# Expert rows added to the residual on chip, block by block, in a hybrid decoder step on one core

## The chip, the cores and the metric

The kernel runs on one core of one Trainium2 chip. The time is the device time of one launch in microseconds (us). Three runs of the kernel before gave 1507.12 us as their median (1506.14 to 1514.86). Engines are named as the profile names them: PE (matrix products; PEld are its weight loads), DVE (vector), ACT (scalar), POOL (GpSimd) and SP, whose queue issues most transfers. A name with q (SPq, PEldq) is that engine's sequencer.

## What is computed

One decoder layer in float32 for 336 token rows (272 of a prompt with its meta tokens, 64 of eight running sequences): state-space and attention branches are merged, and a mixture of experts follows. The change lies in that last part:

```python
topl, topi = lax.top_k(el_sel, 2)                       # two of 32 experts per token
topw = jax.nn.softmax(topl, axis=-1) * wgrp[:, None]
hb = jax.nn.silu(xb @ w_gate[e]) * (xb @ w_up[e])       # 1024 -> 512
y  = (hb @ w_down[e]) * wr[:, None]                     # 512 -> 1024, one row per (token, expert)
h  = h + segment_sum(y, row_tok)                        # each token adds its two rows
y_prompt = rmsnorm(hp, final_norm_g)[:, 16:]; y_sample = rmsnorm(hs, final_norm_g)
```

## The kernel before, in words

Phases follow one another, each in a block of its own that all engines enter and leave together: setup, state-space mixer, attention, merge, routing (`route_phase`), experts (`moe_phase`, L1564), final norm (`final_phase`, L1715).

**Slots and blocks.** Every (token, expert) pair gets a slot. Expert e owns block e with 32 slots; pairs beyond 32 of an expert go to one of up to 20 spare blocks, numbered from 32 on. How many blocks there are is known only at run time (`blocks_of`, L1585). In this trace it is 33: there are 33 loads of down weights.

**One block** (`body` on each engine). PE gathers the 32 rows with a selection matrix (`gather_rows`, L1686, 12 matmuls), one block ahead. `gate_up` (L1696) is 32 matmuls, four at a time in four column strips of the array. ACT computes tanh (L1624), DVE forms the hidden rows and transposes them (L1664 to L1669), then transposes the next block's gathered rows (L1659) and builds a later block's selection matrix (`pick`, L1649 to L1655). PE multiplies by the down weights (L1705, 16 matmuls), ACT copies the result out of PSUM (L1627, `y_block`) and issues four transfers that write it to `expert_rows` in HBM (L1630). The trace counts two records for each float32 matmul.

**Weights.** A block needs 6.29 MB: gate, up and down, 2 MB each (L1550, L1556). Three sets of buffers rotate. SP issues gate and up of block b when gate_up of block b-3 is done, and down of block b when down of block b-3 is done.

**Order.** `each_block` (L1587) is a loop over blocks 0 to 29 in groups of six, and then a loop over groups of six up to block 53 in which each block sits in an `If` (L1595). Every engine runs through the untaken `If`s by itself.

**After the blocks.** `final_phase` gathers each token's two rows from HBM by six indirect transfers of POOL (L1745). DVE multiplies them with the two weights and adds them to the residual `xtok` (L1766 to L1771), 128, 128 and 80 rows at a time. ACT sums the squares (L1758), POOL takes the power -1/2 (L1750, L1752), DVE scales (L1775), SP sends the output. An early write (L897) in the attention phase sets the spare blocks' rows in HBM to zero.

## Time and profile before

| | |
|---|---|
| runs, median (lowest to highest) | 1507.12 us (1506.14 to 1514.86) |
| span of the profiled execution | 1502.6 us, 4.5 us under the median of the runs |
| PE / DVE / ACT / POOL busy | 77% / 31% / 16% / 14% of the span |
| mean granted PE clock | 0.877 of 2.4 GHz |
| bytes moved | 315.69 MB, mean 210 GB/s |
| expert stage, from its block's start to its end | 987.0 to 1473.7 us |

The span runs from the first to the last recorded instruction of one execution. Busy shares are means over stages with different limits, so the expert stage is read by itself: what PE waits for in it, what the transfers carry, and what lies between its last weights and the end.

### The profile page before, as it was taken

Reading aid. Unit: us, or ns where it says so; the run is one execution under the profiler, and the core shown is the slowest. Engines: PE = TensorE matmul, PEld = TensorE weight load, DVE = VectorE, ACT = ScalarE, POOL = GpSimd, SP = SyncE. Lnnn points to the kernel's source line nnn. Section 1 sums busy time; section 2 is a strip of 40 time slices with the busy share of each in tenths; the row PEclk is TensorE's granted clock in tenths of the full one; section 3 lists DMA queues with packets and bytes.
Section 4 is the critical chain, followed back from the end, with each engine's and each line's share of the span. In section 5 each row is a group of like instructions: output and inputs, shape, how many; then the busy total and the mean of one; then the engine's idle time right before and its main releaser. Section 6 shows DMA issues by size and latency. Waiting matters only on the chain. (4 is left out here: it accounts for less than half of the span.)

```text
span 1502.6 us, 22749 instructions
## 1 busy us (share of the span) xinstructions
PE 1150.9 (77%) x7953; PEld 729.8 (49%) x7953; DVE 464.5 (31%) x1117; ACT 234.5 (16%) x646; POOL 207.2 (14%) x402
## 2 busy tenths in 40 slices
PE   5899999999995898877899999666565656565650
PEld 3666667666763455554566664443232333232320
DVE  2235654656455574333000001331111111111113
ACT  1132233223322353222000000000000000000000
POOL 3033433344324111010000000000000000000003
PEclk9799999999997998999899999678887888787875
DMA  6033424332422226542965360299999999999963
GB/s 197 20 113 88 115 84 143 104 99 84 143 59 56 51 49 175 133 148 84 255 155 134 80 232 0 77 413 426 429 428 428 428 427 429 429 427 428 428 283 123
DMA packets 171882, 315.69 MB, mean 210 GB/s; under 512 B 22162, under 2 KB 153810, under 8 KB 159170
## 3 DMA queue, kind: packets, MB, share of 16 engines
q1 hardware_dynamic: 161842, 303.34, 56.1%
q0 software_dynamic: 2048, 6.95, 1.6%
q10 hardware_dynamic: 7952, 4.88, 1.1%
q8 instruction: 24, 0.39, 0.1%
q14 instruction: 16, 0.13, 0.0%
HBM read 296.02 MB, written 19.11 MB: 210 GB/s over the span
## 5 line engine op out<-in xcount | busy, mean ns | idle before, releaser
L1696 PE MATMUL ph<-w_gate_up,x_gathered 128*32 128x256 f32 x1408 | 121.8, 521 | 108.7 <-DMA w_gate_up<-in_w_exp_up 108.1
L669 PE MATMUL psg<-stretch 128*128 128x336 f32 x512 | 159.8, 477 | 11.3 <-DVE h_sample_out L647 9.6
L1696 PEld LDWEIGHTS ph<-w_gate_up,x_gathered 128*32 128x32 f32 x1408 | 60.5, 148 | 170.1 <-issue 98.1
L669 PEld LDWEIGHTS psg<-stretch 128*128 128x128 f32 x512 | 103.7, 204 | 69.2 <-DVE h_sample_out L647 15.4
L1664 DVE SCALAR_TENSOR_TENSOR h_gate<-h_tanh,ph 128x128 f32<-128x128 f32 x33 | 9.5, 287 | 387.3 <-ACT h_tanh L1624 387.3
L1696 PE MATMUL ph<-stretch,x_gathered 128*32 128x256 f32 x704 | 60.7, 519 | 57.9 <-DMA stretch<-in_w_exp_up 57.9
L584 DVE SCALAR_TENSOR_TENSOR x_conv<-x_padded,conv_wh,x_conv 128x360 f32<-128x360 f32 x96 | 56.9, 593 | 101.0 <-ACT x_conv L533 90.0
L678 PE MATMUL psg<-stretch 128*128 128x256 f32 (+1 forms) x384 | 84.5, 380 | 0.0
L1346 PE MATMUL psm<-stretch,w_merge 128*128 128x336 f32 x256 | 75.8, 455 | 6.9 <-DMA w_merge<-in_w_in 6.9
L1745 POOL DMA_INDIRECT y_expert<-expert_rows,slot_i x6 | 5.7, 958 | 505.8 <-PEq L1715 504.2
L678 PEld LDWEIGHTS psg<-stretch 128*128 128x128 f32 (+1 forms) x384 | 67.3, 177 | 14.5
L1351 PE MATMUL psm<-yT,w_merge 128*128 128x336 f32 x256 | 73.6, 446 | 0.0
L1696 PEld LDWEIGHTS ph<-stretch,x_gathered 128*32 128x32 f32 x704 | 31.1, 148 | 87.3 <-issue 75.9
L1705 PE MATMUL py<-w_down,h_t 128*32 128x256 f32 x1056 | 63.8, 382 | 11.7 <-DVE h_t L1669 11.7
L1346 PEld LDWEIGHTS psm<-stretch,w_merge 128*128 128x128 f32 x256 | 49.7, 194 | 31.6 <-issue 8.8
L1624 ACT ACTIVATE h_tanh<-ph 128x128 f32<-128x128 f32 x33 | 9.1, 277 | 352.5 <-PE ph L1696 352.5
L1308 DVE SCALAR_TENSOR_TENSOR mix_part<-gate_tanh,psm 128x336 f32<-128x336 f32 x16 | 7.3, 499 | 178.1 <-PE psm L1354 178.1
L1351 PEld LDWEIGHTS psm<-yT,w_merge 128*128 128x128 f32 x256 | 48.6, 190 | 23.7
L1686 PE MATMUL px<-yT,block_rows 128*32 128x256 f32 (+1 forms) x816 | 51.7, 387 | 10.0 <-DVE block_rows L1654 10.0
L1705 PEld LDWEIGHTS py<-w_down,h_t 128*32 128x32 f32 x1056 | 33.4, 109 | 42.2 <-DVE h_t L1669 15.1
L1093 PE MATMUL psa<-stretch,w_q 128*128 128x336 f32 x128 | 40.4, 471 | 14.0 <-DVE k_and_c L1002 12.6
L1362 PE MATMUL psm<-w_out_sb,stretch 128*128 128x512 f32 (+1 forms) x96 | 41.4, 593 | 1.8 <-DVE stretch L1313 1.8
(415 smaller groups left out, 1659.4 us busy)
## 6 DMA issues: line engine op xcount, KB each, us to landing
w_down<-in_w_exp_down SPq DMA_DIRECT2D x33, 2048.0 KB, 40.4
w_gate_up<-in_w_exp_gate SPq DMA_DIRECT2D x22, 2048.0 KB, 33.8
w_gate_up<-in_w_exp_up SPq DMA_DIRECT2D x22, 2048.0 KB, 38.4
stretch<-in_w_exp_gate SPq DMA_DIRECT2D x11, 2048.0 KB, 34.1
stretch<-in_w_exp_up SPq DMA_DIRECT2D x11, 2048.0 KB, 38.7
stretch<-in_w_in SPq DMA_DIRECT2D x16, 1024.0 KB, 5.3
stretch<-in_w_in SPq DMA_DIRECT2D x16, 512.0 KB, 7.5
h<-in_state_ssm SPq DMA_DIRECT2D x16, 512.0 KB, 4.8
```

The lines of the kernel that those rows point to most:

```text
L584: i = v.scalar_tensor_tensor(xc[:, m, :], xp[:, m, w:w + 360], S["conv_wh"][:, w, bass.ds(o, 1)], xc[:, m, :], ALU.mult, ALU.add)
L669: mm = pe.matmul(ps[m][:, 0:T], wg[:, k, P * m:P * m + P], S["xnT"][:, k, :], start=(k == 0), stop=(k == KT - 1))
L678: mm = pe.matmul(ps[4 + t // 2][0:r, 256 * (t % 2):256 * (t % 2) + 256], S["xnT"][:, k, COL[t]:COL[t] + r], wg[:, k, 512:768], start=(k == ...
L1093: mm = pe.matmul(ps[0][:, 0:T], wq[:, k, :, :], S["xnT"][:, k, :], start=(k == 0), stop=(k == KT - 1))
L1346: mm = pe.matmul(ps[4 * h + j][:, 0:T], wm[h][:, 8 * j + k, :], S["xnT"][:, k, :], start=(k == 0), stop=(k == KT - 1))
L1351: pe.matmul(ps[4 * h + 2][:, 0:T], wm[h][:, 16 + k, :], S["yT"][:, k, :], start=(k == 0), stop=(k == 15))
L1362: mm = pe.matmul(ps[2 * t + h][0:r, :], mixT[:, k, COL[t]:COL[t] + r], wo[:, k, 512 * h:512 * h + 512], start=(k == 0), stop=(k == KT - 1))
L1624: act.activation(th[:, :], ph[h][:, 0:P], ACT.Tanh, scale=0.5).then_inc(th_ok, 1)
L1664: v.scalar_tensor_tensor(hg[:, :], th[:, :], 1.0, ph[h][:, 0:P], ALU.add, ALU.mult)
L1686: mm = pe.matmul(px[h][32 * j:32 * j + 32, 0:256], sel[h][0:r, t, :], S["hn"][0:r, t, 256 * j:256 * j + 256], start=(t == 0), stop=(t == 2))
L1696: mm = pe.matmul(ph[h][32 * j:32 * j + 32, 0:256], xg[h][:, k, :], w_gu[w][:, :, k, P * j:P * j + P], start=(k == 0), stop=(k == KT - 1))
L1705: mm = pe.matmul(py[h][32 * j:32 * j + 32, 0:256], ht[:, k, :], w_dn[w][:, k, 256 * j:256 * j + 256], start=(k == 0), stop=(k == 3))
```

## The change

- The rows of a block are no longer written to HBM. DVE builds a matrix of weights (`weigh`): entry (slot, token) holds the token's routing weight if the token has that slot. PE multiplies it with the block's rows (`scatter`), in four row strips of the array, into four banks of PSUM, for tokens 0 to 255 first (`scatter(h, (0, 1))`, 8 matmuls), then for the last 80 (`scatter(h, (2,))`, 4 matmuls) into the columns that the first token tile has left. DVE adds both to `xtok` (`add_a`, two additions; `add_b`, one). The second scatter waits for `add_a` of the same block, and the next block's gate_up stands behind it in PE's order.
- In block 0, PE also spreads slots and weights of all tokens over the partitions (12 matmuls), from four copies that DVE makes, and DVE copies them out of PSUM.
- Blocks 0 to 5 and 24 to 31 are written out; 6 to 23 are a loop. Between 23 and 24 is a loop of 20 rounds with one `If` in each, which holds a spare block. The spare block's weights go to buffer set 2; SP loads them when block 23 is through its down product, and loads nothing further until all spare blocks are through theirs.
- The indirect gathers, `expert_rows`, its early zeroing, and `final_phase`'s own block go; the final norm stands at the end of the expert block, and its gains (`final_g`) are loaded at the start of that block.
- Semaphores of the setup are cleared by SP at the start of the mixer for use again.

```diff
-def load_gate_up(eng, A, S, h, e):
+def load_gate_up(eng, A, S, h, e, done):
...
-        def each_block(eng, nblk, body):
-
-            sure = NE // UNROLL
-            with eng.Fori(0, sure) as i:
-                for u in range(UNROLL):
-                    body(UNROLL * i + u, u, i)
-            with eng.Fori(sure, -(-NBLK // UNROLL)) as i:
-                for u in range(UNROLL):
-                    with eng.If(UNROLL * i + u < nblk):
-                        body(UNROLL * i + u, u, i)
+        def in_order(eng, nblk, body, spare):
+
+            for b in range(UNROLL):
+                body(b, b, 0)
+            with eng.Fori(1, MAIN // UNROLL) as i:
+                for u in range(UNROLL):
+                    body(UNROLL * i + u, u, i)
+            with eng.Fori(0, NOVER) as o:
+                with eng.If(o + NE < nblk):
+                    spare(o)
+            for b in range(MAIN, NE):
+                body(b, b % UNROLL, b // UNROLL)
 
         @block.sync
         def _(sp):
             nblk = blocks_of(sp)
+            sp.dma_start(fg[:, :], A["final_norm_g"].partition_broadcast(P)).then_inc(g_in, 16)
...
+            for b in range(3, MAIN + 2):
+                load(b)
+
+            sp.wait_ge(gu_ps, MAIN)
+            sp.wait_ge(y_ps, MAIN)
+            sp.sem_inc(o_y, 1)
+            with sp.Fori(0, NOVER) as o:
+                with sp.If(o + NE < nblk):
+                    e = sp.value_load(S["blk_e"][0:1, bass.ds(o, 1)], min_val=0, max_val=NE - 1)
+                    sp.wait_ge(o_y, o + 1)
+                    load_gate_up(sp, A, S, 2, e, o_gu_in)
+                    load_down(sp, A, S, 2, e, o_dn_in)
+            sp.wait_ge(o_y, sp.value_load(S["blk_e"][0:1, NOVER + 1:NOVER + 2], min_val=1, max_val=NOVER + 1))
+            for b in range(MAIN + 2, NE):
+                load(b)
...
-                for j in range(4):
-                    act.dma_start(ydram[bass.ds(BLK * b, BLK), j, :], yr[h][32 * j:32 * j + 32, :]
-                                  ).then_inc(y_sent[h], 16)
...
+            def weigh(to, row, done):
+
+                v.drain()
+                for j in range(2):
+                    v.scalar_tensor_tensor(sel2[:, j, :], sw_bc[:, j, :], row[:, 0:1], sw_bc[:, 2 + j, :],
+                                           ALU.is_equal, ALU.mult)
+                v.drain()
+                v.tensor_tensor(to, sel2[:, 0, :], sel2[:, 1, :], ALU.add).then_inc(done, 1)
+                v.tensor_scalar(row[:, :], row[:, :], float(BLK), None, ALU.add)
...
+            def add(t):
+                r, c = ROWS[t], 256 * (t % 2)
+                x = S["xtok"][0:r, t, :].rearrange("p (j d) -> p j d", j=4)
+                return v.tensor_tensor(x, x, sc[0:r, :, c:c + 256], ALU.add)
...
+            def scatter(h, tiles, done, by=None):
+
+                for t in tiles:
+                    r, c = ROWS[t], 256 * (t % 2)
+                    for j in range(4):
+                        q = slice(32 * j, 32 * j + 32)
+                        mm = pe.matmul(sc[0:r, j, c:c + 256], (wsel[h] if by is None else by)[q, COL[t]:COL[t] + r], yr[h][q, :],
+                                       start=True, stop=True)
+                mm.then_inc(done, 1)
...
+                down(h, w, y_ps)
+                pe.wait_ge(y_ev, b + 1)
+                pe.wait_ge(ws_ok, b + 1)
+                if not (static and b == 0):
+                    pe.wait_ge(eb_ok, b)
+                scatter(h, (0, 1), sa_ps)
+                pe.wait_ge(ea_ok, b + 1)
+                scatter(h, (2,), sb_ps)
...
-            v.memset(blank, 0.0)
```

## Rows read from the trace of the kernel before

**Rows 1.** The page's slices: GB/s moved in 40 equal slices of the span.
```profile
GB/s 197 20 113 88 115 84 143 104 99 84 143 59 56 51 49 175 133 148 84 255 155 134 80 232 0 77 413 426 429 428 428 428 427 429 429 427 428 428 283 123
```

**Rows 2.** Windows of the expert stage: length, engines' busy us, PE clock, DMA share, GB/s.
```profile
980.00:995.00 15.00, 4.92 (x44) 2.01 (x48) 7.71 (x29) 0.00 (x0) 0.00 (x0) 0.50 1.00 428
...
1385.00:1400.00 15.00, 9.03 (x120) 4.76 (x120) 2.00 (x7) 0.66 (x2) 0.00 (x0) 0.77 1.01 428
```

**Rows 3.** DMA issues: engine, count, KB each, median us from issue to landing.
```profile
w_down<-in_w_exp_down SPq DMA_DIRECT2D x33, 2048.0 KB, 40.4
...
expert_rows<-y_block ACTq DMA_DIRECT2D x132, 32.0 KB, 7.9
...
final_g<-in_final_norm_g SPq DMA_DIRECT2D x1, 512.0 KB, 3.3
```

**Rows 4.** Timeline of SP: start us, us, issues of gate weights for blocks 3, 7, 32.
```profile
998.81 0.33 SPq L1550 DMA_DIRECT2D w_gate_up<-in_w_exp_gate  x1
...
1033.86 0.33 SPq L1550 DMA_DIRECT2D w_gate_up<-in_w_exp_gate  x1
...
1409.38 0.35 SPq L1550 DMA_DIRECT2D stretch<-in_w_exp_gate  x1
```

**Rows 5.** Timeline of all engines, blocks 1 and 2, whose weights were early.
```profile
1002.25 3.66 PE L1696 MATMUL ph<-w_gate_up,x_gathered 128*32 128x256 f32 x64
...
1005.96 0.33 SPq L1550 DMA_DIRECT2D w_gate_up<-in_w_exp_gate  x1
...
1007.48 1.93 PE L1705 MATMUL py<-w_down,h_t 128*32 128x256 f32 x32 [0.27 <-DVE h_t L1669]
...
1009.47 0.33 SPq L1556 DMA_DIRECT2D w_down<-in_w_exp_down  x1
1009.48 0.39 ACT L1627 ACTIVATE y_block<-py 128x256 f32<-128x256 f32 x1 [3.23 <-PE py L1705]
...
1012.92 0.33 SPq L1550 DMA_DIRECT2D stretch<-in_w_exp_gate  x1
```

**Rows 6.** Timeline of PE: gate_up of blocks 26 and 32, behind a wait for weights.
```profile
1358.94 3.64 PE L1696 MATMUL ph<-stretch,x_gathered 128*32 128x256 f32 x32 [5.28 <-DMA stretch<-in_w_exp_up]
...
1448.92 6.54 PE L1696 MATMUL ph<-stretch,x_gathered 128*32 128x256 f32 x64 [5.78 <-DMA stretch<-in_w_exp_up]
```

**Rows 7.** Timeline of PE in the mixer: three matmuls that alternate between two row strips.
```profile
119.60 1.98 PE L753 MATMUL psg<-b_by_seq,x_wend 32*128 32x512 f32 x6
```

**Rows 8.** Groups on DVE: an addition that reads PSUM, and the zeroing memset's single instruction.
```profile
L647 DVE TENSOR_TENSOR h_sample_out<-h_sample_out,psg 128x512 f32<-128x512 f32 x32 | 20.6, 684 | 1.2
...
L996 DVE MEMSET stretch<- 128x1024 f32 x1 | 0.9, 912 | 0.2 <-issue 0.2
```

**Rows 9.** Lines L1595, L1593, L1564: PE's sequencer, ns min/median/max, first and last start.
```profile
L1595 PEldq COMPARE_BRANCH  x24: 67/215/3525, 1411.7 to 1473.0; - x24
...
L1593 PEldq COMPARE_BRANCH  x4: 83/218/232, 1465.4 to 1473.3; - x4
...
L1564 PEldq DRAIN  x1: 13/13/13, 1473.5 to 1473.5; - x1
```

**Rows 10.** Timeline from the last block's copy to the end of the span.
```profile
1459.33 0.38 ACT L1627 ACTIVATE y_block<-py 128x256 f32<-128x256 f32 x1 [3.53 <-PE py L1705]
...
1486.22 0.20 POOL L1750 TENSOR_SCALAR ss<-ss 128x1 f32<-128x1 f32 x1 [4.45 <-ACT xsq L1758]
...
1487.55 0.82 POOL L1752 TENSOR_TENSOR ss<-ss,mhalf 128x1 f32<-128x1 f32 x1 [1.13 <-issue]
...
1492.69 1.22 DVE L1771 TENSOR_TENSOR xtok<-xtok,y_expert 80x1024 f32<-80x1024 f32 x1
...
1497.05 0.55 POOL L1752 TENSOR_TENSOR ss<-ss,mhalf 80x1 f32<-80x1 f32 x1
```

**Rows 11.** Windows behind PE gaps of 2.43 and 3.32 us: PE busy, granted clock, DMA.
```profile
640.50:641.50 1.00, 0.92 (x8) 1.00 0.00 0
...
710.70:712.00 1.30, 0.63 (x7) 0.50 0.00 0
```

More of the change, by code:

```diff
@@ L59 @@
 UNROLL = 6
-SLOTS = -(-NBLK // UNROLL) * UNROLL * BLK
+MAIN = 24
 OVER_K = (T - 1) // BLK
@@ L426, in _ @@
             sp.sem_inc(states_sent, 48)
+            for s in S["past_sems"]:
+                sp.sem_clear(s)
             def load_h(g):
@@ L1272, in _ @@
                     load(2 * i + h, h)
[L1274 to L1275 removed]
+            load_gate_up(sp, A, S, 0, 0, S["gate_up_in"][0])
+            load_down(sp, A, S, 0, 0, S["down_in"][0])
         @block.gpsimd
@@ L1763, in _, with pick @@
         def _(v):
-            for t, r in enumerate(ROWS):
-                v.wait_ge(ye_in[min(t, 1)], 64 if t else 32)
-                v.tensor_scalar(ye[0:r, t, 0, :], ye[0:r, t, 0, :], S["topw"][0:r, t, 0:1], None, ALU.mult)
+            nblk = blocks_of(v)
+            v.tensor_copy(rel[:, :, :], S["slot"][:, :, :])
+            v.tensor_scalar(rel_o[:, :, :], S["slot"][:, :, :], -float(NE * BLK), None, ALU.add)
+            def pick(h, r_, done):
                 v.drain()
-                v.scalar_tensor_tensor(ye[0:r, t, 1, :], ye[0:r, t, 1, :], S["topw"][0:r, t, 1:2], ye[0:r, t, 0, :],
-                                       ALU.mult, ALU.add)
+                v.tensor_tensor(eq[:, :, :, :].rearrange("p t j c -> p (t j) c"),
+                                bc(S["iota"][:, :].unsqueeze(1), [P, 6, BLK]),
+                                bc(r_[:, :, :].rearrange("p t j -> p (t j)").unsqueeze(2), [P, 6, BLK]),
+                                ALU.is_equal)
@@ new lines, in gathered, with hidden @@
+            def gathered(h, ready, n, done):
+                v.wait_ge(ready, n)
+                v.transpose(xg[h][:, :, :], px[:, 0:256].rearrange("p (s k) -> p k s", k=KT)).then_inc(done, 1)
+            def hidden(h, done):
+                v.scalar_tensor_tensor(hg[:, :], th[:, :], 1.0, ph[h][:, 0:P], ALU.add, ALU.mult)
+                v.drain()
+                v.scalar_tensor_tensor(hrow[:, :], hg[:, :], 0.5, ph[h][:, P:2 * P], ALU.mult, ALU.mult)
+                v.drain()
+                v.transpose(ht[:, :, :], hrow[:, :].rearrange("p (s k) -> p k s", k=4)).then_inc(done, 1)
@@ new lines, in add, with add_a, add_b, body @@
+            def add(t):
+                r, c = ROWS[t], 256 * (t % 2)
+                x = S["xtok"][0:r, t, :].rearrange("p (j d) -> p j d", j=4)
+                return v.tensor_tensor(x, x, sc[0:r, :, c:c + 256], ALU.add)
+            def add_a(ready, n, done):
+                v.wait_ge(ready, n)
+                add(0)
+                add(1).then_inc(done, 1)
+            def add_b(ready, n, done):
+                v.wait_ge(ready, n)
+                add(2).then_inc(done, 1)
+            def body(b, u, i):
+                h = u % 2
+                static = isinstance(b, int)
+                v.wait_ge(th_ok, b + 1)
+                hidden(h, ht_ok)
+                if not (static and b == NE - 1):
+                    gathered(1 - h, xr_ps, b + 2, xt_ok)
+                if static and b == 0:
+                    v.wait_ge(bc_ps, 1)
+                    v.tensor_copy(sw_bc, sc[:, :, 0:T])
+                    v.drain()
+                    v.wait_ge(row_ok, 1)
+                    weigh(wsel[0], row_s, ws_ok)
+                if not (static and b >= NE - 2):
+                    pick(h, rel, sel_ok)
+                if not (static and b == NE - 1):
+                    weigh(wsel[1 - h], row_s, ws_ok)
+                    add_a(sa_ps, b + 1, ea_ok)
+                    add_b(sb_ps, b + 1, eb_ok)
@@ new lines, in spare @@
+            def spare(o):
+                pick(0, rel_o, o_sel)
+                weigh(wsel_o[:, :], row_so, o_sel)
+                gathered(1, o_xr, o + 1, o_xt)
+                v.wait_ge(o_th, o + 1)
+                hidden(0, o_ht)
+                add_a(o_sa, o + 1, o_ea)
+                add_b(o_sb, o + 1, o_eb)
+            pick(0, rel, sel_ok)
+            for q, src in enumerate((S["slot"], S["topw"])):
+                for j in range(2):
+                    v.tensor_copy(srep[:, q, j, :, :], bc(src[:, :, j:j + 1], [P, 3, P])).then_inc(rep_ok, 1)
@@ L1772, in _ @@
+            gathered(0, xr_ps, 1, xt_ok)
+            pick(1, rel, sel_ok)
+            in_order(v, nblk, body, spare)
+            v.wait_ge(sa_ps, NE)
+            add(0).then_inc(h_ok, 1)
+            add(1).then_inc(ea_ok, 1)
+            v.wait_ge(sb_ps, NE)
+            add(2).then_inc(h_ok, 1)
             v.wait_ge(g_in, 16)
```

279 lines of the change are left out of this document (129 added, 150 removed).

## The prediction

> **What bounds the kernel now.** I read the slices first [rows 1]: from the 27th slice on the chip moves 413 to 429 GB/s, slice after slice, and that is the expert stage. Finer windows [rows 2] show what sort of bound it is: 428 GB/s in 980 to 995 us, when only weights flow, and the same 428 in 1385 to 1400 us, when expert rows are written beside them. So the sum of all bytes is fixed, and what is not written could be read. The list of transfers [rows 3] gives those bytes: 6.29 MB of weights a block and four writes of 32 KB. SP's issues [rows 4] give the period: from block 4's gate_up to block 29's 375.5 us, 15.02 us a block for 25 blocks. 6.42 MB at 428 GB/s are 15.0 us: the weights set the pace, and PE waits 5 to 6 us for them in each block [rows 6].
>
> Blocks 1 and 2 show what PE needs when nothing is late: 6.96 us from one gate_up's end to the next [rows 5]. So PE has about 8 us to spare in a block, and the question is how much of them the change takes. Last, the end [rows 9, 10]: the last weights let gate_up start at 1448.92 [rows 6], ACT copies the last result at 1459.33, PE's sequencer reaches the block's end only at 1473.5, and the span ends at 1502.6: 53.7 us in which no weights are awaited.
>
> **The change, part by part.** I work forward from one point: gate_up of the 27th block in order, block 26 before and the spare block after. Before, it starts at 1358.94 [rows 6].
>
> *Writes gone.* 131 KB a block at 428 GB/s are 0.306 us. 25 blocks lie ahead of that point: -7.7 us. If the writes cost nothing beside the reads it would be 0; the equal sums of [rows 2] speak for the full price.
>
> *Block 0.* PE's 12 spreading matmuls (some 3 us), DVE's copy (1344 columns, about 1.5 by the 0.684 us for 512 [rows 8]), then `pick`, two `weigh` and the additions stand in a row before block 1's gate_up. I put its end 17 us behind block 0's, where [rows 5] against [rows 4] have 7.15. Block 4's loads wait for it, while block 3's, issued at 998.81, keep the transfers busy for 14.7 us and start about 2 us after issue. `final_g`'s 0.5 MB fills a short hole before that. Net +2.4 us, with ends 0 and 6.
>
> *The zeroing.* Its memset stands between others on DVE while PE waits for them: -0.9 us [rows 8]. Its 2.8 MB write, the setup's semaphores and the routing's one instruction fewer and one more lie beside longer waits of SP or weigh about the same: 0. If that cover were gone, about 1 us.
>
> So the spare block's gate_up starts at 1358.94 - 7.7 + 2.4 - 0.9 = 1352.7.
>
> *One block on PE after the change.* To the 6.96 us come: ACT's copy (0.39 us, 0.46 with wake-up [rows 5]); the first scatter; two additions of 128x1024 from PSUM, by [rows 8] 0.684 + 512 x 1.04 ns = 1.22 us each, 2.55 with the wake-ups; the second scatter. Are four row strips worked on at once? The nearest row is [rows 7]: three matmuls of 512 columns that alternate between two strips end after 1.98 us. Down products of 256 columns cost 0.43 us for four at once (1.93 us for four groups and a tail [rows 5]), so three of 512 one after another would take 2.6 us; two units and a tail are 1.98. So strips run together. I take 0.43 us for a group of four and 0.28 for the tail: 1.14 and 0.71 us. Sum 11.8, with four more waits and two changes of array shape 12.2 us, warm. `weigh` (three passes over 336 columns, 1.75 us) is done on DVE before the first scatter is.
>
> The Trainium skill ("TensorE: Matmul & The Clock Gate", part 3, "Measured speedup vs the span model") states 3.07 times for four row strips, not 4. By it a group would be 0.56 us, a block 0.4 us longer and the end 2.7 us later; no row here shows four strips.
>
> 12.2 is below 14.7, the period of weights alone, so in blocks 1 to 23 the additions are hidden by the weights, and an idle PE costs nothing there. What would lay them bare is any stop in the weights, and the change makes one.
>
> *The spare block.* Its weights come behind those of 24 and 25. PE, which has them in its order before block 24, waits. Behind the spare weights the queue is empty: block 26 needs the same buffers, and SP waits until the spare block's down product. From gate_up's start to ACT's copy the last block before took 10.4 us [rows 6, 10]: 1363.1. Then copy, scatter, two additions, scatter, third addition: 6.2 us: 1369.3.
>
> *The untaken rounds.* 19 of the loop's 20 `If`s are skipped, on PE too. Before, PE's rounds of six `If`s and one jump back go from the first such jump at 1465.4 to the fourth at 1473.3 [rows 9]: 7.9 us for 18 `If`s and 3 jumps, 0.44 us each if jumps back are free, 0.38 for either if they cost alike. After, each round has one of both: 0.44 to 1.0 us, taken 0.75, so 14.3 us: 1383.6. Before, these skips were paid once after the last block; now they are paid with six blocks of weights still to be loaded. Block 27's weights wait for block 24's gate_up, so they don't refill the gap, and the rest of the stage hangs on PE: 24 to 31 follow each other at PE's pace. By weights alone, block 31's gate_up would be due about 20 us before PE gets there.
>
> *Seven blocks to block 31's gate_up.* At 12.2 warm. But PE stands still for 2.6 us in each for the additions. Behind a gap of 2.43 us the granted clock was 1.00 (2.4 GHz), behind one of 3.32 it fell to 0.50 (1.2 GHz) after a us of work [rows 11]. A cold gate_up takes 6.54 us against 3.66 [rows 6, 5]. I take half of the blocks to pay half of that, 13.0 us, and the first one 2.9 more: 93.9 us: 1477.5.
>
> *The end.* 7.2 us to the down product, 0.46 + 1.14, then the additions: the third ends 13.5 us after gate_up's start. POOL has three tiles to treat, from 11.7 us on; one takes 2.15 us (1486.22 to 1488.37 [rows 10]), more beside DVE, say 2.9: done at 20.3. From POOL's last result at 1497.60 to the span's end are 5.0 us. So 25.3 us where 53.7 were: 1502.8 us.
>
> Against 1502.6 that is no change; with the 4.5 us by which the median of the runs lies above the span: **1507 us**. Gains of 36 us (the end 28.4, writes 7.7) go into the stop around the spare block and PE's pace behind it. By the bounds of pace (12.2 to 14.4: -5.6 to +9.8), skips (-5.9 to +4.8, one fetch of 3.5 us as in [rows 9] on top) and block 0, this case spans 1494 to 1525.
>
> **Rivals.**
>
> *Quick.* The stop is shorter: PE stays warm, the strips cost no extra waits (11.8 a block: -8.4), skips at the low end (-5.9), no loss in block 0 (-2.4): 1491 us. For it: PE's median jump is 0.215 us only [rows 9], and the first window of [rows 11]. Against: each is at its lower end.
>
> *Cold clock.* The gap at the additions lets the clock fall in every block. Then a block takes 12.2 + 2.9 and its scatters twice their time, some 16 us: 7 x 3 = +21 behind the spare block, and above the 14.7 of the weights, so that most of blocks 1 to 23 add a few tenths each: 1531 us. For it [rows 11], second window; against it, that a late PE has no wait for weights left, so only the shorter gap. The Trainium skill ("TensorE: Matmul & The Clock Gate", "HAM oscillation") states that idle gaps between bursts put the clock back to its low level again and again; by that rule this case would be the one.
>
> *Strips in turn.* If matmuls in four row strips run one after another, the first scatter takes 8 x 0.43, the second 4 x 0.43: +3.9 us, 16.1 a block. The place is PE's order between two gate_ups; it decides as soon as a block is longer than 14.7 us, for then PE sets the pace from block 1 on: the spare block starts 37 us later, seven blocks add 22 and the ends 8: 1573 us. Against it stands [rows 7], for two strips only.
>
> **How the numbers follow.** Forecast 0.40, quick 0.32, cold 0.16, in turn 0.09, 0.03 for something else. One per cent, about what can be told from no change, is 1492 to 1522 us. Faster: two thirds of quick and a little else, 0.23. Slower: the colder and serial cases and the upper end of the forecast, 0.28. Same: 0.49. The range drops strips in turn and the outermost of the quick and cold cases: 1484 to 1538 us.
>
> **What would show it.** In the profile after: 428 GB/s from block 4 to block 25 at 14.7 us a block; first scatter about 1.1 us for 8 matmuls; additions of 1.2 us; a hole in the slices of GB/s near 1355 to 1390 us in two parts, one up to block 26's weights, one until block 24's gate_up; 0.75 us a round in PE's sequencer; 13 us between the gate_ups of 24 to 31 with no wait for weights; 25 us from the last gate_up's start to the end. Wrong it would be if PE waited for weights in blocks 28 to 31, if PE set the pace before block 23, or if rounds cost several us.

## The result and the profile after

The changed kernel takes **1515.42 us** (median of 18 runs, 1510.61 to 1522.08), the kernel before 1509.24 beside it (18 runs, 1502.02 to 1514.86): a ratio of 1.004, 95% interval 1.0026 to 1.0054. It is a little slower; I had forecast no change.

The profiled execution spans 1510.7 us, 8.1 more than before. The last barrier ahead of the expert block splits this. It is passed at 987.0 us before and at 990.2 after; from there the **expert stage** takes 515.6 us before and 520.5 after. The 3.2 us ahead of it can't be put down to the change: of two kernels with the same code up to the barrier, the one before passes it at 987.0 and b_six (below) at 994.6; of those with the change's code there, the one profiled above at 990.2 and a_fg_late at 997.6. In the mixer groups the profile shows a part of the spread: the period of a group is 48.6 to 50.5 us and now and then 53.0, with a lower granted clock (0.87 for 254 to 307 us of after, against 0.93 to 0.97). So every kernel below is read by its stage, counted from its own barrier.

The page of after, GB/s in its 40 slices; [rows 1] is the line of before:
```profile
GB/s 195 19 112 105 97 83 142 97 104 83 142 59 57 50 49 126 109 145 80 254 154 139 89 217 0 99 413 401 426 427 426 426 427 425 428 426 203 395 427 49
```
The predicted hole is there (203, 395). Before, the stream runs to the end and a long tail follows; now the tail is one slice.

Timeline of after, from the spare block's products to the last transfer (start, duration, engine and line, in brackets the idle time before it and what ended it):
```profile
1362.58 5.49 PE L1799 MATMUL php<-stretch,x_gathered 128*32 128x256 f32 x64 [16.25 <-DMA stretch<-in_w_exp_up]
...
1371.71 0.35 SPq L1546 DMA_DIRECT2D stretch<-in_w_exp_gate  x1
...
1372.15 1.15 PE L1816 MATMUL scattered<-y_block,spare_weights 32*128 32x256 f32 x16 [0.50 <-ACT y_block L1677]
...
1375.77 0.68 PE L1816 MATMUL scattered<-y_block,spare_weights 32*80 32x256 f32 x8 [2.47 <-DVE xtok L1727]
...
1392.76 5.76 PE L1799 MATMUL php<-w_gate_up,x_gathered 128*32 128x256 f32 x64 [16.31 <-issue]
...
1398.57 0.33 SPq L1546 DMA_DIRECT2D w_gate_up<-in_w_exp_gate  x1
...
1461.04 5.35 PE L1799 MATMUL php<-stretch,x_gathered 128*32 128x256 f32 x64
...
1474.01 0.67 PE L1816 MATMUL scattered<-y_block,yT 32*80 32x256 f32 x8 [2.48 <-DVE xtok L1727]
...
1474.62 3.66 PE L1799 MATMUL php<-w_gate_up,x_gathered 128*32 128x256 f32 x64
...
1486.99 4.73 PE L1799 MATMUL php<-w_gate_up,x_gathered 128*32 128x256 f32 x64
...
1507.69 0.58 SPq L1646 DMA_DIRECT2D out_y_p<-xtok  x1
```
PE waits 16.25 us for the spare weights. SP loads block 26 only at 1371.71, when the spare's down product is done, and block 27 at 1398.57, behind block 24's gate_up. In between PE runs the 19 untaken rounds (`<-issue`). From 1392.76 on no gate_up waits for weights: blocks follow at 13.57 us (1461.04 to 1474.62; the last one 12.37), with a gap of 2.48 us for VectorE in each.

The line of the spare loop in PE's sequencer (ns min/median/max, first and last start): 20 rounds from 1378.1 to 1392.5, 0.76 us each, though the branch itself is 0.22:
```profile
L1607 PEldq COMPARE_BRANCH  x20: 86/218/237, 1378.1 to 1392.5; - x20
```

Windows of after (length; busy us of PE, PEld, DVE, ACT and POOL, in brackets their instructions; granted clock, DMA share, GB/s). The stream has a first hole at 1016 to 1024 us, where block 4's loads wait for block 1's gate_up; the prediction has it in its term for block 0. Then comes the large one.
```profile
1012.20:1016.20 4.00, 1.49 (x12) 0.56 (x16) 2.72 (x5) 0.00 (x0) 0.00 (x0) 0.50 1.00 430
1016.20:1020.20 4.00, 4.00 (x60) 2.07 (x56) 0.95 (x1) 0.00 (x0) 0.00 (x0) 0.75 0.91 389
1020.20:1024.20 4.00, 3.63 (x64) 1.66 (x56) 2.80 (x9) 0.29 (x2) 0.00 (x0) 1.00 0.66 205
...
1355.00:1370.00 15.00, 5.77 (x72) 2.71 (x76) 0.98 (x3) 0.28 (x1) 0.00 (x0) 0.62 0.53 224
1370.00:1385.00 15.00, 3.47 (x56) 1.72 (x48) 3.57 (x3) 0.38 (x1) 0.00 (x0) 0.72 0.83 336
1385.00:1400.00 15.00, 7.05 (x88) 3.84 (x88) 0.96 (x4) 0.28 (x1) 0.00 (x0) 0.60 0.28 100
```

Queues over 240 us of steady stream, 87 to 327 us behind the barrier (packets, MB, share of the 16 engines). q1 carries the weights, q10 the writes, q8 instructions (the profile's name for them). Before:
```profile
DMA packets 9956, 102.74 MB, mean 428 GB/s; under 512 B 1779, under 2 KB 3813, under 8 KB 3813
q1 hardware_dynamic: 6911, 100.65, 98.2%
q10 hardware_dynamic: 3045, 2.09, 2.7%
```
After:
```profile
DMA packets 7019, 102.26 MB, mean 426 GB/s; under 512 B 777, under 2 KB 777, under 8 KB 777
q1 hardware_dynamic: 6993, 101.85, 100.0%
q8 instruction: 24, 0.39, 0.7%
```
2.09 MB of writes are gone, and only 1.20 MB more weights flow: 0.39 MB are now instructions, and the sum is 0.48 MB lower.

### The profile page after: what moved, and what is told of

Same layout as the page of the kernel before. It is cut to its first block and busy times, and to the rows that moved or that the text cites. A ratio compares the mean times of both kernels' runs of the same rounds, so it can differ in the third digit from the quotient of the medians.

```text
span 1510.7 us, 24208 instructions
## 1 busy us (share of the span) xinstructions
PE 1209.7 (80%) x8745; PEld 755.7 (50%) x8745; DVE 628.1 (42%) x1337; ACT 234.4 (16%) x646; POOL 200.7 (13%) x402
## 5 line engine op out<-in xcount | busy, mean ns | idle before, releaser
L1727 DVE TENSOR_TENSOR xtok<-xtok,scattered 128x1024 f32<-128x1024 f32 (+1 forms) x99 | 117.8, 1217 | 60.0 <-PE scattered L1816 60.0
L1816 PE MATMUL scattered<-y_block,yT 32*128 32x256 f32 (+1 forms) x768 | 62.0, 423 | 97.6 <-DVE xtok L1727 80.4
L1799 PE MATMUL php<-w_gate_up,x_gathered 128*32 128x256 f32 x1408 | 115.8, 501 | 28.7 <-issue 28.1
L1799 PEld LDWEIGHTS php<-w_gate_up,x_gathered 128*32 128x32 f32 x1408 | 56.3, 142 | 88.3 <-issue 74.0
L1816 PEld LDWEIGHTS scattered<-y_block,yT 32*128 32x128 f32 (+1 forms) x768 | 31.2, 174 | 126.6 <-DVE xtok L1727 93.3
L1718 DVE SCALAR_TENSOR_TENSOR h_gate<-h_tanh,php 128x128 f32<-128x128 f32 x33 | 9.5, 288 | 186.1 <-ACT h_tanh L1669 164.5
L1806 PE MATMUL php<-w_down,h_t 128*32 128x256 f32 x1056 | 63.8, 382 | 11.8 <-DVE h_t L1722 11.8
L1799 PE MATMUL php<-stretch,x_gathered 128*32 128x256 f32 x704 | 56.4, 491 | 16.3 <-DMA stretch<-in_w_exp_up 16.3
L1669 ACT ACTIVATE h_tanh<-php 128x128 f32<-128x128 f32 x32 | 8.9, 277 | 353.6 <-PE php L1799 353.6
L1347 PEld LDWEIGHTS psm<-yT,w_merge 128*128 128x128 f32 x256 | 48.7, 190 | 23.7
L1806 PEld LDWEIGHTS php<-w_down,h_t 128*32 128x32 f32 x1056 | 31.2, 110 | 44.1 <-DVE h_t L1722 20.1
```

The source lines that it names most:

```text
L1347: pe.matmul(ps[4 * h + 2][:, 0:T], wm[h][:, 16 + k, :], S["yT"][:, k, :], start=(k == 0), stop=(k == 15))
L1669: act.activation(th[:, :], ph[h][:, 0:P], ACT.Tanh, scale=0.5).then_inc(th_ok, 1)
L1718: v.scalar_tensor_tensor(hg[:, :], th[:, :], 1.0, ph[h][:, 0:P], ALU.add, ALU.mult)
L1727: return v.tensor_tensor(x, x, sc[0:r, :, c:c + 256], ALU.add)
L1799: mm = pe.matmul(ph[h][32 * j:32 * j + 32, :], xg[x][:, k, :], w_gu[w][:, :, k, P * j:P * j + P], start=(k == 0), stop=(k == KT - 1))
L1806: mm = pe.matmul(py[h][32 * j:32 * j + 32, :], ht[:, k, :], w_dn[w][:, k, 256 * j:256 * j + 256], start=(k == 0), stop=(k == 3))
```

## The experiments

All of them in one table. "Spare" is the start of the spare block's gate_up counted from the barrier, "stage" runs from the barrier to the end of the profiled span; the ratio is that of the times to the kernel before, with its 95% interval.

| kernel | barrier | spare | stage | median | ratio |
|---|---|---|---|---|---|
| before | 987.0 | (block 26: 371.9) | 515.6 | 1509.24 | 1 |
| after | 990.2 | 372.4 | 520.5 | 1515.42 | 1.004 [1.0026, 1.0054] |
| e1_one_round | 993.8 | 372.7 | 506.0 | 1500.27 | 0.9944 [0.9921, 0.9968] |
| e2_late_second | 993.8 | 370.4 | 504.8 | 1500.02 | 0.9942 [0.9919, 0.9964] |
| e3_spare_last | 990.4 | last | 507.1 | 1501.56 | 0.9955 [0.9935, 0.9976] |
| e4_no_spare | 990.4 | none | 471.5 | 1462.52 | 0.9695 [0.967, 0.972] |
| best1 | 994.3 | last | 494.5 | 1487.67 | 0.9858 [0.9835, 0.9881] |
| best2 | 992.6 | last | 487.3 | 1481.25 | 0.981 [0.9788, 0.9832] |
| b_six | 994.6 | (372.0) | 506.2 | 1500.99 | 0.9938 [0.9914, 0.9962] |
| b_thin | 996.6 | (366.7) | 508.9 | 1507.68 | 0.9999 [0.9982, 1.0015] |
| b_twice | 992.2 | (380.1) | 523.6 | 1518.03 | 1.0066 [1.0044, 1.0089] |
| b_shift | 991.8 | (372.3) | 515.8 | 1508.29 | 0.9995 [0.9977, 1.0012] |
| a_clears_late | 991.6 | 372.7 | 520.5 | 1514.48 | 1.0049 [1.0031, 1.0066] |
| a_thin_add | 996.0 | 372.7 | 500.5 | 1497.21 | 0.9911 [0.9885, 0.9937] |
| a_straight | 993.8 | 371.4 | 519.5 | 1513.68 | 1.0047 [1.003, 1.0064] |
| a_fg_late | 997.6 | 372.7 | 520.6 | 1514.8 | 1.0049 [1.0031, 1.0066] |
| a_clean | 991.4 | 369.1 | 501.6 | 1496.89 | 0.9935 [0.9914, 0.9955] |

**The stop and PE's pace behind it.** e1_one_round:
```diff
-            with eng.Fori(0, NOVER) as o:
+            with eng.Fori(0, 1) as o:
```


> The changed kernel with one round of the spare loop in place of 20; the one spare block of this data still runs in it. Theory (the stop at the spare block sets the end: the nineteen untaken rounds lie on PE's path behind it, 19 x 0.758 us = 14.4 us in the trace of after, and from there PE sets the pace): the last eight blocks start 14.4 us earlier, but the weights of block 27 on still arrive one block per 14.8 us behind the refill, so PE may wait for them again; the time falls by 10 to 14.4 us, to 1501 to 1505 us against 1515 for the changed kernel, about 0.5% below the kernel before. Rival 1 (the stream of weights paces the tail, the rounds run beside it): a fall of 0 to 4 us. Rival 2 (the loss lies ahead of the expert stage, in the block that starts 3.2 us later): no fall.

The stage falls by 14.5 us: the 19 rounds lie bare, and PE still sets the pace behind them.

e2_late_second, PE's order (VectorE's third addition moves with it):
```diff
+                if not (static and b in (0, MAIN)):
+                    pe.wait_ge(ea_ok, b)
+                    scatter(1 - h, (2,), sb_ps)      # of block b - 1
...
                 scatter(h, (0, 1), sa_ps)
-                pe.wait_ge(ea_ok, b + 1)
-                scatter(h, (2,), sb_ps)
```


> The changed kernel with the second scatter of each block (the last 80 rows) issued one block later, behind the gather of the next block, so that PE does not stand for VectorE's two additions; the last of them is flushed ahead of the spare loop and at the end. Theory (behind the stop PE's own block period of 13.57 us paces the tail, and 2.47 us of it is the wait for the additions, with some 1 us more for matmuls that start slowly behind the gap): the seven periods shrink to 10 to 11 us or to what the weights allow, 7 x 2.5 = 17 us less at the most, 10 us if the weights become late again; 1498 to 1505 us. Rival 1 (the weights pace the tail and the additions are hidden): 0 to 4 us less. Rival 2 (VectorE becomes the bound as its work only moves): no change.

The stage falls by 15.7 us. Timeline of PE in e2 behind the stop:
```profile
1415.71 3.66 PE L1804 MATMUL php<-stretch,x_gathered 128*32 128x256 f32 x64
...
1420.60 0.67 PE L1821 MATMUL scattered<-y_block,yT 32*80 32x256 f32 x8
...
1421.20 1.93 PE L1811 MATMUL php<-w_down,h_t 128*32 128x256 f32 x32
...
1423.64 1.15 PE L1821 MATMUL scattered<-y_block,yT 32*128 32x256 f32 x16 [0.50 <-ACT y_block L1672]
...
1424.72 3.66 PE L1804 MATMUL php<-w_gate_up,x_gathered 128*32 128x256 f32 x64
```
A block takes 9.01 us where it took 13.57: the gap of 2.47 is gone, and gate_up takes 3.66 instead of 5.35. So the additions cost twice, as a wait and as a slower clock behind it: 0.72 and 0.66 granted in 1461.04 to 1463.00 and 1463.00 to 1466.40 us of after (a part of it at 1.2 GHz, 0.50), 1.00 (2.4 GHz) in the same stretch of e2's block (1415.71 to 1419.40). PE now runs into the weights again, and the last three blocks wait for them, which caps the gain. The hole at the start goes too; e2's windows 26 to 34 us behind the barrier, where after has 389 and 205:
```profile
1019.80:1023.80 4.00, 3.50 (x60) 1.82 (x56) 3.55 (x8) 0.38 (x1) 0.00 (x0) 1.00 1.02 430
1023.80:1027.80 4.00, 4.00 (x80) 2.44 (x76) 2.71 (x5) 0.28 (x1) 0.00 (x0) 1.00 1.00 426
```

e3_spare_last, with the norm behind it all:
```diff
-MAIN = 24
+MAIN = 30
...
-            for b in range(3, MAIN + 2):
+            for b in range(3, NE):
                 load(b)
```
and the spare loop of each engine moved behind block 31.

> The changed kernel with the spare loop (all 20 rounds) behind block 31 instead of between blocks 23 and 24, and the loads of the 32 blocks issued without a break; the spare block's weights are then the last, as before, and the norm follows it. Theory (the stop of the stream in the middle, two loads issued only when the spare's products are done and the refill of the three buffers, costs more than it hides): the stream runs through block 31, then stops once for the spare (its load waits for nothing but its buffer), its tail of 6 us, the 19 untaken rounds of 14.4 us and the norm of some 13 us follow; 10 to 18 us less than the changed kernel, 1497 to 1505 us. Rival 1 (the place of the spare does not matter, since the stop only moves to the end, uncovered): within 4 us of the changed kernel. Rival 2 (at the end the rounds and the norm lie bare, which the middle hid): 5 to 15 us more than the changed kernel.

13.4 us less: the theory. The rest of the stop stays at the end, where VectorE's 19 untaken rounds hold the norm back by 9 us: its last addition ends at 1476.85, and ScalarE's first square starts at 1486.12.
```profile
1475.63 1.22 DVE L1724 TENSOR_TENSOR xtok<-xtok,scattered 80x1024 f32<-80x1024 f32 x1 [0.80 <-PE scattered L1811]
...
1486.12 1.06 ACT L1679 ACTIVATE w_down<-xtok 128x1024 f32<-128x1024 f32 x1 [14.91 <-DVEq L1772]
```

e4_no_spare:
```diff
-            with eng.Fori(0, NOVER) as o:
-                with eng.If(o + NE < nblk):
-                    spare(o)
```
and SP's wait and loop for it are gone too. Left out are the rows past the 32nd of an expert.

> The changed kernel without any spare block: the rows beyond the 32nd of an expert are left out of the sum, and the load order is 0 to 31 with no break. Theory (the stop at the spare costs its weights of 14.8 us and some 35 us of emptied queues, untaken rounds and PE's pace behind them): 45 to 52 us less, 1463 to 1470 us. Rival 1 (the stream never really loses more than the spare's own bytes): 14.8 us less, 1500 us. Rival 2 (PE at 13.6 us a block is the pace of the whole stage, so the spare's removal takes out its own block of PE work): some 25 to 30 us less.

49.0 us less, of which the spare's weights are 14.8: the stop cost 34 us beyond them.

**The writes' price.** b_thin (31 of 32 written rows left out) and b_twice, from the kernel before:
```diff
-  act.dma_start(ydram[bass.ds(BLK * b, BLK), j, :], yr[h][32 * j:32 * j + 32, :]
+  act.dma_start(ydram[bass.ds(BLK * b, 1), j, :], yr[h][32 * j:32 * j + 1, :]        # b_thin
+  act.dma_start(ydram2[bass.ds(BLK * b, BLK), j, :], yr[h][32 * j:32 * j + 32, :]   # b_twice, a second one
```


> The kernel before with each write of the expert rows cut to one of its 32 rows (the issues, waits and the final gather stay; the other 31 rows read back are zeros, so the expert part of most rows is left out); the zero fill ahead of the gather is enlarged to all rows. Read as the time from the start of the expert block to the start of the spare block's gate and up products, which my prediction let fall by 25 x 0.306 = 7.7 us for the writes. Theory (the writes' bytes are paid in the stream of weights, as the prediction had it, and the other 5.7 us of the miss come from what the change adds at the start of the stream): 7 to 9 us earlier, and 9 to 11 us less in all. Rival (the writes lie in gaps that the stream of reads leaves anyway): 0 to 3 us earlier, 0 to 3 us less in all.

> The kernel before with each write of the expert rows issued twice, the second time to another tensor (4.3 MB more written in all, 4 more issues on ScalarE per block). Theory (written bytes are paid at the rate of the stream): the spare block's gate and up products start 7 to 9 us later counted from the start of the expert block, and the whole takes 9 to 11 us more, about 1518 us. Rival (writes lie in gaps of the stream): 0 to 3 us later.

Doubled, they put block 26 8.2 us later, as the theory has it; the stage is 8.0 longer and the median 9.1 above that of before beside it (1508.93), within its 9 to 11. Cut, they bring 5.2 us by block 26 and 6.7 in the stage, between theory and rival (its barrier comes at 996.6 us, so that the median shows little); what is missing by block 26 is found below. The queues of b_thin over the same 240 us show the exchange:
```profile
q1 hardware_dynamic: 7055, 102.73, 100.6%
q10 hardware_dynamic: 131, 0.07, 0.1%
```
2.02 MB less written, 2.08 MB more weights: byte for byte, in the kernel before. In the changed one 1.20 MB came of 2.09.

**What eats the gain ahead of the spare block.** a_thin_add:
```diff
-                return v.tensor_tensor(x, x, sc[0:r, :, c:c + 256], ALU.add)
+                x = x[:, :, 0:16]
+                return v.tensor_tensor(x, x, sc[0:r, :, c:c + 16], ALU.add)
```

> The changed kernel with VectorE's additions cut to 64 of the 1024 columns of each row (most of the expert part of the result is left out); products, waits and loads stay. Two things are read in its trace: the hole in the stream at 1016 to 1024 us, where the changed kernel moved 389 and 205 GB/s in two windows of 4 us, and the rate from 1030 to 1300 us, 426 GB/s there against 428 in the kernel before. Theory (the first blocks' own PE time, the wait for additions in it, delays the loads of blocks 3 and 4 and makes the hole; the 2 GB/s are something else): the hole is gone or under half, the spare's gate and up products start 2 to 3 us earlier counted from the start of the expert block (372.4 us before), the rate stays at 426; behind the spare a block takes about 9 to 10 us and the weights pace the last ones, and the stage takes 14 to 18 us less than its 520.5. Rival (the additions' own traffic slows the stream): the rate goes back to 428 GB/s and another 1.6 us is gained before the spare.

Three of the theory's figures miss: the hole keeps over half of its size (401 and 307 GB/s), the spare starts no earlier, and the stage falls by 20.0 us, more than 14 to 18. The rate stays at 426, so the rival falls. In this kernel the weights pace most of the stage: four blocks take 58.73 us (14.68 each, 1174.84 to 1233.57), but the two around a jump back in PE's loop 30.88. a_straight tests that jump, a_fg_late moves the issue of final_g, and a_clean joins both to e2's order:
```diff
-            for b in range(UNROLL):
-                body(b, b, 0)
-            with eng.Fori(1, MAIN // UNROLL) as i:
-                for u in range(UNROLL):
-                    body(UNROLL * i + u, u, i)
+            for b in range(MAIN):                               # a_straight
+                body(b, b % UNROLL, b // UNROLL)
...
-            sp.dma_start(fg[:, :], A["final_norm_g"].partition_broadcast(P)).then_inc(g_in, 16)
...
                 load(b)                                         # block 31
+            sp.dma_start(fg[:, :], A["final_norm_g"].partition_broadcast(P)).then_inc(g_in, 16)   # a_fg_late
```

> The changed kernel with blocks 0 to 23 written out, no loop of six and so no jump back. Theory (each of the jumps that PE makes, 6.1 us, also costs the stream of weights some 1.5 us): the spare's gate and up products start 3 to 4.5 us earlier than the 372.4 us after the start of the expert block, and the stage takes 516 to 518 us in place of 520.5. Rival (the stream's queue is deep enough, the jumps are hidden): 371.5 to 373 us, 520 to 521 us in all.

> The changed kernel with the load of final_g issued behind the last block's weights instead of at the start. Theory (its 0.52 MB are paid at the stream's rate, 1.2 us, as the prediction had it): the spare's gate and up products start at 371.2 us from the start of the expert block in place of 372.4. Rival (it also takes the queues when blocks 3 and 4 refill, and deepens the hole): 369 to 370.5 us. The end is not hurt, since the norm needs it only 13 us behind the last block.

> The changed kernel with three edits: second scatter behind the next block's gather (no hole in the stream at the start), blocks 0 to 23 written out (no jumps back), final_g loaded last. Theory (hole 2.0 to 2.4 us, jumps 3 to 4.5, final_g 1.2, and nothing else ate the gain of the writes): the spare's gate and up products start at 364 to 366.5 us from the start of the expert block, where the prediction had 365.7 with final_g in it, and the stage takes 497 to 500 us where the late second scatter alone took 504.8. Rival (another cost, such as the uneven end of the stream, holds 2 us or more of it): 367 to 370 us.

a_straight: 1.0 us, so the jumps are hidden and my theory of them falls. a_fg_late: nothing at all. Its windows from 26 us behind the barrier say why:
```profile
1023.60:1027.60 4.00, 4.00 (x60) 2.03 (x56) 1.02 (x1) 0.00 (x0) 0.00 (x0) 0.73 0.69 291
1027.60:1031.60 4.00, 3.72 (x68) 1.70 (x60) 2.69 (x9) 0.28 (x1) 0.00 (x0) 1.00 0.59 180
```
The hole is deeper by 0.49 MB, just final_g's 0.52. It ends when SP may load again, which waits for PE, so what is not read ahead of it only makes it wider. a_clean has no hole; there final_g and the jumps together bring 1.3 us against e2 (370.4 to 369.1), no more than final_g's bytes. But it stays over the theory's 366.5: the rival is right, some cost is left.

**The end of the stream.** The windows show the rival's own example, an uneven end. Before, at its last weights, the full rate holds until gate_up has started, and within 4 us from there all is over:
```profile
1448.00:1451.00 3.00, 2.08 (x20) 0.99 (x24) 0.00 (x0) 0.00 (x0) 0.00 (x0) 0.50 0.99 417
1451.00:1454.00 3.00, 3.00 (x32) 1.38 (x28) 0.00 (x0) 0.00 (x0) 0.00 (x0) 0.50 0.36 144
```
After, at the spare weights, the rate falls to about half from 1359 us on, ahead of gate_up's start at 1362.58:
```profile
1356.20:1359.20 3.00, 0.00 (x0) 0.00 (x0) 0.00 (x0) 0.00 (x0) 0.00 (x0) 0.50 1.03 437
1359.20:1362.20 3.00, 0.00 (x0) 0.00 (x0) 0.00 (x0) 0.00 (x0) 0.00 (x0) 0.50 0.66 279
1362.20:1365.20 3.00, 2.62 (x28) 1.25 (x32) 0.00 (x0) 0.00 (x0) 0.00 (x0) 0.50 0.46 197
```
Each transfer signals its landing in 16 steps, and PE waits for the last. The traces keep the time of each step. For the down weights of block 25, just ahead of the point that I count to, the last step comes behind the mean of the 16 by 1.7 us before, 1.4 to 1.9 in b_six, b_twice and b_shift, 3.6 in b_thin, 3.8 after, 3.1 in a_straight, 4.6 in a_thin_add, 4.2 in e2 and 4.3 in a_clean. The 1.9 us more in b_thin than before are what its 5.2 us lack to the theory's 7, and the 0.8 more in a_thin_add than after would eat what its smaller hole gains.

**Ahead of the stage.** a_clears_late, and b_shift from the kernel before:
```diff
-            for s in S["past_sems"]:
-                sp.sem_clear(s)
...
             load_h(0)
+            for s in S["past_sems"]:                            # a_clears_late
+                sp.sem_clear(s)
...
+            for _ in range(21):                                 # b_shift, ahead of load_h(0)
+                sp.sem_clear(unused)
```

> The changed kernel with SyncE's 21 semaphore clears at the start of the mixer block placed behind the first load of the state instead of ahead of it. In the traces the mixer block ends at 486.1 us in every kernel with the change and at 483.7 before, the group from 254 to 307 us runs at a mean granted clock of 0.87 there against 0.93 to 0.97, and the first load is issued 1.28 us later. Theory (the clears' shift of the first group by 1.3 us moves where the clock falls, and that costs the 2.5 us): the mixer block ends at 483.7 us again and the whole is about 2.5 us shorter, 1513 us. Rival (the place where the clock falls comes from elsewhere, such as the 0.13 us by which the block starts later, or is not repeatable): it ends at 486.1 us as before, no change.

> The kernel before with 21 clears of a semaphore that nothing uses on SyncE ahead of the first load of the state, where the changed kernel has its clears; nothing else. Theory (shifting that load by some 1.2 us is enough to move where PE's clock falls in the mixer groups): the mixer block ends at another time than 483.7 us, 486 as in the changed kernels or some other value 1 to 4 us off, with the group that differs showing another granted clock, and the stage of the experts, counted from its own start, stays at 515.6 us within 1. Rival (the clears have nothing to do with it): 483.5 to 483.9 us again.

The mixer block ends at 482.1 and 484.5 us, the stages stay (520.5, 515.8), and no time changes. But b_six, with the code of before up to the barrier, ends it at 487.6, so none of this can be put down to the clears.

**The old tail and a better order.** b_six, from the kernel before:
```diff
-            with eng.Fori(sure, -(-NBLK // UNROLL)) as i:
+            with eng.Fori(sure, sure + 1) as i:
```

> The kernel before with the second loop of blocks cut from four rounds of six to one (the spare block of this data is in it, 18 blocks that are tested and not run go). Theory (those 18 untaken tests lie bare between the last block and the gather of the outputs, as the prediction took it for the end that the change removes): 7 to 9 us less, 1500 to 1502 us. Rival (other work at the end hides them): 0 to 2 us less.

9.4 us less in the stage: the untaken blocks lay bare at the end, slightly above the bound.

best1 joins e2's order, e3's place of the spare block (loads of all blocks without a break) and
```diff
-            with eng.Fori(0, NOVER) as o:
-                with eng.If(o + NE < nblk):
-                    spare(o)
+            with eng.If(NE < nblk):
+                with eng.Fori(0, nblk - NE) as o:
+                    spare(o)
```


> Three edits of the changed kernel together: the second scatter of a block is issued behind the next block's gather; the spare loop runs exactly as many rounds as there are spare blocks; it stands behind block 31 and the loads of all 33 blocks are issued without a break. Theory (33 blocks of weights of 14.8 us each without a stop, and behind the last of them a bare tail of one block and the norm, some 27 us): 996 + 15 for the start of the stream + 32 x 14.8 less what two buffers had ahead, an end at 1475 to 1485 us, 2% below the kernel before. Rival 1 (PE's pace, not the weights, sets the stage also without the wait for the additions): 1495 us or more. Rival 2 (the spare's load waits for its buffer and its selection, and the stop comes back at the end): 1490 to 1500 us.

1487.67 us, above the theory's 1485. Timeline of best1 at the end:
```profile
1440.51 6.11 PE L1799 MATMUL php<-w_gate_up,x_gathered 128*32 128x256 f32 x64 [4.64 <-DMA w_gate_up<-in_w_exp_up]
...
1456.29 0.36 DVE L1693 TENSOR_TENSOR slot_eq<-iota,slot_rel_spare 128x192 f32<-128x192 f32 x1
...
1458.83 2.79 PE L1792 MATMUL px<-yT,block_rows 128*32 128x256 f32 x24 [3.92 <-DVE spare_weights L1708]
...
1462.27 5.48 PE L1799 MATMUL php<-stretch,x_gathered 128*32 128x256 f32 x64 [0.65 <-DVE x_gathered L1713]
```
The spare block waits for its own selection, not for its weights. best2 selects and gathers the first spare block's rows beside blocks 30 and 31:
```diff
+                else:                                           # PE, block 31, behind gate_up
+                    pe.wait_ge(o_sel, 2)
+                    gather_rows(0, o_xr)
...
+                if static and b == NE - 2:                      # DVE, block 30
+                    pick(0, rel_o, o_sel)
+                    weigh(wsel_o[:, :], row_so, o_sel)
```

> The three edits of the version with all of them (second scatter behind the next gather, as many rounds as spare blocks, spare last and the loads without a break), and the spare block's selection and gather taken ahead of block 31's products of the down weights. In the trace of that version the last stream has ended, but the spare's gate and up products start only at 1462.27 us, behind VectorE's selection (1456.3 to 1458.9) and PE's gather (1458.83 to 1461.7); block 31's started at 1440.51, and a block of weights takes 14.8 us. Theory (the bare chain of the selection is all that holds the spare back): it starts 14.8 us behind block 31, the stage from the start of the expert block falls from 494.5 to 487 or 488 us, and the whole to 1480 or 1481 us at the same start. Rival (its weights, whose load is issued only at 1420.87, land later than 1455): 0 to 3 us less.

PE in best2, blocks 31 and spare:
```profile
1438.46 3.66 PE L1807 MATMUL php<-w_gate_up,x_gathered 128*32 128x256 f32 x64 [2.75 <-DMA w_gate_up<-in_w_exp_up]
...
1453.64 5.26 PE L1807 MATMUL php<-stretch,x_gathered 128*32 128x256 f32 x64 [2.53 <-DMA stretch<-in_w_exp_up]
```
Now both wait for weights, 15.2 us apart (14.8 by the theory), and the stage takes 487.3 us, as the theory has it. best2 takes 1481.25 us and beats both kernels, the one before by 1.9%. Not all of this is the change's: the kernel before paid 9.4 us for untaken blocks of its own. Against b_six, which does not, best2 is 1.3% faster (1481.25 to 1500.99, both beside the same runs of before).

## Why the prediction was wrong

The mechanism was right: the gain at the end was paid back by the stop at the spare block, and e1 to e4 show each part of it. The step that failed is the sum for the start of the spare block's gate_up, which came out too early. Counted from the barrier, step by step:

- **The spare block's gate_up**: forecast 366.6 us, measured 372.4, +5.8. (1352.7 less 987.0 is the 365.7 that I set a_clean against, but the 0.9 us of the zeroing lie ahead of the barrier: its memset runs at 487.6 us.) This is the miss.
- From there to ACT's copy 10.4 forecast, 9.1 measured; spare tail 6.2 and 6.0; rounds 14.3 and 15.0; seven blocks 93.9 and 94.2; the end 25.3 and 23.7: together -2.1, which hides a third of the miss.

The sum is +3.7; the forecast had 516.7 for the stage, 1.1 above before, and 520.5 came. The other 4.1 us of the span lie ahead of the barrier, which the forecast had at 986.1. With one code it came at 987.0 and at 994.6, so no run here shows whether the zeroing's 0.9 us were won. Median and span lie 4.7 us apart after (1515.42 and 1510.7), 4.5 in the forecast.

The agreement of the seven blocks is luck. Without the slower clock a block takes 11.9 us (13.57 less the 1.69 by which gate_up is longer) and not 12.2, which is 2.2 less in all; the clock costs 11.0 and not 8.5.

Where the 5.8 us come from:
- **Writes, 3.3 us.** I argued from [rows 2] that all bytes share one fixed sum, and took 0.306 us a block. b_twice bears that price out in the kernel before, and so does b_thin with the landing below. In the changed one weights gain 1.20 MB in 240 us: 6.29 MB pass in 14.83 us instead of 15.00, 0.17 a block, 4.4 us by that point in place of 7.7. 0.39 of the 0.89 MB missing are instructions, which I had left out; why the sum also fell from 428 to 426 GB/s stays open. It isn't the additions (a_thin_add) and isn't the loop (a_straight).
- **Block 0 and final_g, 1.2 us.** I put both at 2.4. Block 1's gate_up ends 18.4 us behind block 0's, 17 by the forecast, which had the additions ahead of it: it starts 25.6 us behind the barrier (15.2 before, 20.8 in e2), and block 4's loads wait for it. The hole (389 and 205 GB/s) lacks 1.05 MB, 2.4 us, and final_g's 0.52 MB are 1.2 more. With the second scatter out of the way (e2) the hole is gone and the spare starts 2.0 earlier.
- **The last of 16 parts, 2.1 us.** The sum counts bytes, as if a block were there when its share of the stream had passed. PE waits for the last part, and that came 3.8 us behind the mean after, 1.7 before; the sum had no term for it. Why the parts drift apart is open. An instruction packet takes its DMA engine 1.0 to 1.1 us, a weight packet of the same 16 KB 0.62, and in after the last part falls back in steps (at 139, 229 and 304 us); but b_thin drifts too, with no instruction packet in those 240 us.

These are 6.6 us where 5.8 were lost, so each is good to about a us.

The rivals: *quick* did not come. *Cold clock* was right in kind, wrong in size: most blocks behind the stop run their gate_up in 5.35 us, but a block took 13.57 and not 16. By the rule that I quoted from the Trainium skill ("TensorE: Matmul & The Clock Gate", "HAM oscillation") this would have been the case; the page tells it of waits for transfers, which are longer than the 2.48 us here. The trace agrees that gaps between bursts bring the lower clock, but only for part of a gate_up, and not each time: behind the same gap block 30's took 3.66 us (1474.62). *Strips in turn* is excluded: the first scatter takes 1.15 us (forecast 1.14) and the second 0.67 (0.71). The 3.07 times for four row strips that the Trainium skill ("TensorE: Matmul & The Clock Gate", part 3, "Measured speedup vs the span model") states does not hold as I used it, as the price of each group of four: that would have made 0.56 us of a group and 1.40 of the first scatter. With the tail counted in, the second scatter comes near it: four products in turn and a tail would be 2.00 us, 3.0 times its 0.67.

Of what I said would show me wrong, one is half true, that PE sets the pace before block 23: no gate_up of blocks 1 to 23 of after waits for weights. The stream ran full at 426 GB/s all the same; PE had fallen behind in the first blocks, ran at 14.1 us a block, its two jumps back included (25.6 to 336.0 us behind the barrier), and had not caught up at block 23, which starts at 325.6 in e2.

## What to carry to other kernels

Price a stop in a saturated stream by what must happen before the next load may be issued, and by everything that the slower engine does until the queue is full again: here 34 us for one spare block, of which 14.5 were loop rounds that did nothing and could be left out. A wait on the other engine that is hidden while weights are late becomes the pace as soon as the engine is late, and it costs twice if the clock falls in it; put the next block's work in between. Bytes saved ahead of a hole that another engine ends are worth nothing, so look first for where the stream is not bound by itself. And a transfer is there when the last of its 16 parts is: compare the last with the mean before pricing a stream by its bytes alone.

## What the runs showed of the hardware

An untaken `If` in a loop costs PE 0.76 us a round while its branch instruction shows 0.22. The jump back over six blocks costs PE 6.1 and 6.3 us in after; in before, the jump back over its own, shorter six blocks costs 0.2 us, and so do the jumps of the short spare loop. In after and then in before (ns min/median/max, first and last start):
```profile
L1604 PEldq COMPARE_BRANCH  x3: 83/6127/6306, 1164.1 to 1338.9; - x3
...
L1590 PEldq COMPARE_BRANCH  x5: 76/207/223, 1052.1 to 1411.3; - x5
```
With it go the 24 instruction packets in 240 us of after, where before has none (a_straight, with these blocks written out, has 20). That the loop's code is loaded anew in each round is the likely reason, but no run tests it. The first scatter, two groups of four products in four row strips, takes 1.15 us, 0.43 a group and the tail, as if the four strips of a group ran together (one group of four products in column strips takes 0.43 too). A doubled write of 131 KB a block cost the stream 0.33 us a block, as its bytes say.
